# Query weights split between the decay levels, four value pages in homes of their own, and part of the next head's first stage behind the sample's scores

## What was changed

It does four things in the mixer. (1) The split of weight unit 5 moves: ACT does it, with the copy of one column in front of it, after level 3's exponential instead of after level 6's, and DVE does its half before the decay products instead of after five of the seven levels of them. (2) Value rows 0 to 3 get homes of their own in every head and their copies no longer wait for key slots; rows 4 to 7 go to slots 0 to 3. (3) The next head's last `first` is cut differently: its second half follows the second group of scores instead of standing ahead of it, and twelve matmuls into an unused bank (`warm`) follow it. (4) The copy of `first` 4 and the split of the next head's unit 2 stand after the copies of key rows 0 and 3 instead of ahead of all.

```diff
-        def v_home(b):
-            return (e["FH"][:, 0:1024], e["S0"], e["RM"][:, 0:1024], e["MK"], e["QH"][:, 0:1024], e["VH"][:, 0:1024],
-                    ring[:, 4 * 1024:5 * 1024], ring[:, 5 * 1024:6 * 1024])[b]
+        def v_home(b, last):
+            own = (accum[:, 0:1024], e["VS"], e["S0"], e["VH"][:, 0:1024])
+            if last:
+                own += (e["FH"][:, 0:1024], e["QH"][:, 0:1024], ring[:, 4 * 1024:5 * 1024], ring[:, 5 * 1024:6 * 1024])
+            return own[b]
...
-                own = v_sem is not None and n >= KV_SLOTS
-                if n >= KV_SLOTS and not own:
-                    eng.wait_ge(kv_used, i * 16 + n - KV_SLOTS + 1)
+                own = n >= NSEQ and (last or row < V_HOMES)
+                if n == NSEQ + 3 and not last:
+                    eng.wait_ge(hg_spilled, 16 * i + 32)
+                    eng.sem_inc(passed, 1)
+                if n >= NSEQ and not own:
+                    eng.wait_ge(kv_used, i * 16 + row - V_HOMES + 1)
                     eng.sem_inc(passed, 1)
...  ACT, head
                     f(t, t, ACT.Exp).then_inc(hg_exp, 1)
-                in_done(i, 7)
-                column(e["KO"], 0)
-                split_in(i, 5)
+                    if lv == 3:
+                        in_done(i, 7)
+                        column(e["KO"], 0)
+                        split_in(i, 5)
...
-                if more:
-                    first(i + 1, 4, 2)
-                    split_in(i, 9)
                 for m in range(NSEQ):
                     act.wait_ge(ktr_done, i * 16 + 2 * m + 1)
...
                     f(k_parts[m % 4][:, 0:512], bank(6), ACT.Copy).then_inc(kta_ok, 1)
+                    if more and m == 0:
+                        first(i + 1, 4, 2)
+                    if more and m == 3:
+                        split_in(i, 9)
...  DVE, head
+                split_w("in", i, 5)
                 v.wait_ge(hg_exp, i * 12 + 4)
...
-                    if lv == 4:
-                        split_w("in", i, 5)
...
-                if more:
-                    split_w("in", i + 1, 2)
                 for m in range(NSEQ):
...
                     v.tensor_copy(k_parts[m % 4][:, 512:1024], bank(7)).then_inc(ktd_ok, 1)
+                    if more and m == 3:
+                        split_w("in", i + 1, 2)
...  PE, head
                     if m % 4 == 3:
-                        if more:
-                            first(i + 1, 5, 2, m - 3, m + 1)
+                        if more and m == 3:
+                            first(i + 1, 5, 2, 0, 4)
...
-                if not more:
+                if more:
+                    first(i + 1, 5, 2, 4, KT)
+                    warm(7, 12)
+                else:
                     warm(2, 16)
...
-                    if more:
-                        kv = [landed(NSEQ + 4 * r + m) for m in range(4)]
+                    if more and r:
+                        kv = [landed(m, 1) for m in range(4)]
                     else:
-                        pe.wait_ge(v_land, 16 * len(SP_PAGES) * NSEQ)
-                        pe.wait_ge(v_odd_land, 16 * len(POOL_PAGES) * NSEQ)
-                        kv = [v_home(4 * r + m) for m in range(4)]
+                        rows = V_HOMES * i + (V_HOMES if more else NSEQ)
+                        pe.wait_ge(v_land, 16 * len(SP_PAGES) * rows)
+                        pe.wait_ge(v_odd_land, 16 * len(POOL_PAGES) * rows)
+                        kv = [v_home(4 * r + m, not more) for m in range(4)]
```

More of the change, by code:

```diff
@@ L36 @@
 KV_SLOTS = 8
+V_HOMES = 4
 K_ORDER = (0, 2, 4, 6, 1, 3, 5, 7)
@@ L199, in trunk_program @@
         e.update(carve((KT + 5) * T, [("P0", T), ("P1", T), ("WT", 1024), ("KV", 3 * 1024),
-                                      ("KTS", 1024), ("WTS", 576)]))
+                                      ("KTS", 1024), ("WTS", 576), ("VS", 1024)]))
         e["QP"] = big[:, 22 * T - 256:22 * T]
@@ L342, in page_row, with load_pages @@
                                    min_val=0, max_val=a["cache_k"].shape[1] - 1) for g in mine]
-        def load_pages(eng, i, mine, land, kept, v_sem=None):
+        def load_pages(eng, i, mine, land, kept, v_sem, last):
             eng.wait_ge(hg_done, i + 1)
@@ L357, in load_pages @@
                     page = kept[row][m] if row < len(kept) else page_row(eng, mine[m:m + 1], row)[0]
-                    home = v_home(row) if own else kv_slot(n)
+                    home = v_home(row, last) if own else kv_slot(n if n < NSEQ else row - V_HOMES)
+                    done = v_sem if own else land[n if n < NSEQ else row - V_HOMES]
                     eng.dma_start(home[:, g * P:(g + 1) * P],
                                   cache[bass.ds(page, 1), :, bass.ds(i, 1), :].rearrange("a p b d -> p (a b d)")
-                                  ).then_inc(v_sem if own else land[n % KV_SLOTS], 16)
+                                  ).then_inc(done, 16)
         block = ctx.enter_context(nc.Block())
@@ L396, in load_kv @@
                     sp.dma_start(heads_out[i], e["VH"][:, 0:T]).then_inc(hg_spilled, 16)
-                load_pages(sp, i, SP_PAGES, kv_land, sp_kept, None if i < HEADS - 1 else v_land)
+                load_pages(sp, i, SP_PAGES, kv_land, sp_kept, v_land, i == HEADS - 1)
             load_in(0, range(7))
@@ L607, in head @@
                         pool.drain().then_inc(x_whole, 1)
-                load_pages(pool, i, POOL_PAGES, kv_odd_land, pool_kept, v_odd_land if last else None)
+                load_pages(pool, i, POOL_PAGES, kv_odd_land, pool_kept, v_odd_land, last)
             with pool.Fori(0, HEADS - 1) as i:
@@ L2113, in scores, with landed @@
                     last.then_inc(qk_done, 1)
-                def landed(n):
+                def landed(s, v=0):
                     for land, mine in ((kv_land, SP_PAGES), (kv_odd_land, POOL_PAGES)):
-                        pe.wait_ge(land[n % KV_SLOTS], 16 * len(mine) * (2 * i + n // KV_SLOTS + 1))
-                    return kv_slot(n)
+                        pe.wait_ge(land[s], 16 * len(mine) * ((2 * i if s < NSEQ - V_HOMES else i) + v + 1))
+                    return kv_slot(s)
                 def keys(m):
```

## The computation

```python
def even_mixer(x, hg_s0, past_k, past_v, lb, lam, lam_init, W, j):
    proj = x @ W['w_in_even'][j]
    hq, hf, hi, hg, dq, dk, dv = jnp.split(proj, IN_SPLITS, axis=-1)
    o_h, s_hg = hgrn2_mix(hq, hf, hi, hg, lb, W['hg_norm_g'][j], hg_s0)
    ...
    if past_k is None:
        o_d = diff_attn_prompt(q, k, v, lam)
    else:
        k_all = jnp.concatenate([past_k.astype(k.dtype), k], axis=1)
        v_all = jnp.concatenate([past_v.astype(v.dtype), v], axis=1)
        o_d = diff_attn_block(q, k_all, v_all, past_k.shape[1], lam)
    o_d = (rms_norm(o_d, W['da_norm_g'][j]) * (1.0 - lam_init)).reshape(B, L, DA_WIDTH).astype(x.dtype)
    out = jnp.concatenate([o_h, o_d], axis=-1) @ W['w_out_even'][j]
    return out, s_hg, k, v
```

## The kernel as it stood

| | us |
|---|---|
| median of 3 runs | 4051.43 (4050.46 to 4055.07) |
| the profiled execution's own time | 4042.49 |
| its span | 4041.0 |
| PE busy in the span | 3698.5 (92%) |
| DVE busy | 1705.0 (42%) |
| ACT busy | 1201.1 (30%) |
| POOL busy | 349.0 (9%) |
| mean granted PE clock, share of full speed | 0.965 |

### One profiled run, no edit

The page is one execution under the profiler, slowest core; times in us unless marked ns, Lnnn a source line. Parts: engine busy times, 40 slices in busy tenths (PEclk is TensorE's granted clock), DMA queues, the critical chain, the costliest instruction groups (busy, mean ns, idle before and its releaser), DMA issues.

```text
span 4041.0 us, 83290 instructions
## 1 busy us (share of the span) xinstructions
PE 3698.5 (92%) x35949; PEld 3406.8 (84%) x35949; DVE 1705.0 (42%) x2323; ACT 1201.1 (30%) x1752; POOL 349.0 (9%) x497
## 2 busy tenths in 40 slices
PE   7979797889999999989999788888879999999989
PEld 7767676778999999988799666666668999999988
DVE  4545454546322222363523355555436322222362
ACT  4242424233212111131222255455424212121141
POOL 2111111311000000011300011111101000000010
PEclk9989898999999999999999798999989999999999
DMA  2322222231111111101222100011011111111102
GB/s 89 86 69 86 69 86 69 63 104 35 44 44 46 42 48 42 59 27 38 65 89 89 58 28 27 27 30 47 7 40 32 48 42 48 42 45 45 53 27 71
DMA packets 314174, 212.64 MB, mean 53 GB/s; under 512 B 26472, under 2 KB 298526, under 8 KB 313822
## 3 DMA queue, kind: packets, MB, share of 16 engines
q1 hardware_dynamic: 300144, 172.01, 14.3%
q0 software_dynamic: 9152, 21.77, 1.9%
q10 hardware_dynamic: 4526, 13.66, 0.9%
HBM read 177.00 MB, written 30.38 MB: 51 GB/s over the span
## 4 chain that ended last, share of the span: by engine, by line
PE 72%; DVE 10%; issue 7%; ACT 4%; DVEq 2%; SPq 2%; ACTq 1%; POOLq 1%; DMA 1%; POOL 0%; PEld 0%; PEldq 0%
PE ps L1947 71%; ACT big L739 2%; DVE big L1265 1%; SPq L359 1%; DVE xa L1571 1%; DVE big L1701 1%; SPq L341 1%; ACT ring L739 1%; DVEq L1276 1%; DVE h_hi L1265 1%; DVE ring L1265 1%; POOLq L607 0%; DVE big L1468 0%; ACTq L881 0%; PE ps L2521 0%
## 5 line engine op out<-in xcount | busy, mean ns | idle before, releaser
L1947 PE MATMUL ps<-h_hi,wparts 128*128 128x364 f32 (+1 forms) x4800 | 981.7, 330 | 10.0 <-DVE h_lo L1265 8.8
L1947 PEld LDWEIGHTS ps<-h_hi,wparts 128*128 128x128 f32 x4800 | 823.7, 188 | 13.0 <-issue 11.8
L1947 PE MATMUL ps<-x_hi,wparts 128*128 128x364 f32 (+1 forms) x3552 | 732.9, 330 | 1.5 <-ACT accum L739 1.5
L1947 PE MATMUL ps<-x_lo,wparts 128*128 128x364 f32 (+1 forms) x3264 | 676.0, 330 | 19.5 <-DVE h_hi L1265 16.4
L1947 PEld LDWEIGHTS ps<-x_hi,wparts 128*128 128x128 f32 x3552 | 611.4, 188 | 2.9 <-ACT accum L739 2.1
L1947 PEld LDWEIGHTS ps<-x_lo,wparts 128*128 128x128 f32 x3264 | 560.5, 188 | 24.6 <-issue 14.9
L739 ACT ACTIVATE wparts<-ring 128x1024 fp32r<-128x1024 f32 x220 | 221.4, 1009 | 839.9 <-PE ps L1947 821.7
L1947 PE MATMUL ps<-h_lo,wparts 128*128 128x364 f32 (+1 forms) x2016 | 460.9, 329 | 0.0
L739 ACT ACTIVATE big<-ps 128x360 f32<-128x360 f32 (+11 forms) x356 | 208.7, 616 | 822.3 <-PE ps L1947 485.0
L1265 DVE TENSOR_TENSOR wparts<-ring,wparts 128x1024 fp32r<-128x1024 f32 x220 | 256.6, 1166 | 393.3 <-ACT wparts L739 375.4
L1947 PE MATMUL ps<-big 64*64 64x64 f32 (+7 forms) x7160 | 321.1, 265 | 62.3 <-ACTq L881 23.1
(11 more groups left out here) (254 smaller groups left out, 3500.9 us busy)
## 6 DMA issues: line engine op xcount, KB each, us to landing
ring<-in_mlp_up SPq DMA_DIRECT2D x64, 512.0 KB, 4.0
ring<-in_mlp_down SPq DMA_DIRECT2D x64, 512.0 KB, 3.7
ring<-in_w_in_even SPq DMA_DIRECT2D x28, 512.0 KB, 5.0
rkv_scratch<-big ACTq DMA_DIRECT2D x24, 544.0 KB, 2.7
big<-rkv_scratch SPq DMA_DIRECT2D x24, 544.0 KB, 5.0
big<-in_cache_k SPq DMA_DIRECT2D x160, 64.0 KB, 1.9
big<-in_cache_v SPq DMA_DIRECT2D x150, 64.0 KB, 1.9
ring<-in_ple_gate SPq DMA_DIRECT2D x16, 512.0 KB, 3.7
```

The source lines that it names most:

```text
L1947: return pe.matmul(out, lhsT, rhs, start=start, stop=stop, skip_group_check=True)
```

## Measured

The kernel now needs 1.3% less time.

The changed kernel takes 3999.18 us (median of 4 runs, 3994.07 to 4007.20) against 4053.01 us for the kernel before: ratio 0.9869, 95% interval [0.9848, 0.9891]. Measured again on another chip it took 4004.18 us against 4049.74, ratio 0.9886 [0.9870, 0.9903]. So it gains 46 to 54 us, where 28 were forecast. The profiled execution took 4007.20 us, 35.3 us less than the one of before: that one lay 10.5 us under its median, this one 8.0 us over it.

A forecast was written before the change was run, and what follows sets the result against it. PE was taken to set the order in the first mixer's four heads, its short idle times being the gain. 11.5 + 6 + 5 + 6 + 3, about 31 us, was kept as 28: 4023 us, range 4009 to 4038.

The forecast's parts named there:

- The clock: Behind the softmax wait, first mixer: clock holds more often, up to 2 us at eighteen small matmuls, 3 counted over three heads.
- The wait for value copies: First mixer, three heads: PE's 11.5 us of waits for value copies should vanish, as copies are issued well before needed.
- ScalarE's copy and split ahead of the key rows: Second key row, first mixer: ACT's copy and weight split no longer hold it up; longest wait 2.1 us, about 5 in all.
- The late half of unit 5: Unit 5, first mixer: its late low half costs PE 11.0 us over four heads; 6 taken, as ACT's bank clearing follows.
- Half of a stage moved into the softmax wait: Softmax wait, first mixer: half of a `first` moves into it, 2.2 us in each of three heads, about 6 in all.
- The added matmuls running over: Softmax wait, three heads: the twelve matmuls may overrun it a little, allowed for in the 3 us counted for the clock.
- Waits that go may uncover others behind them: Whole sum: vanished waits may expose others behind them, so about 31 us is cut to 28.
- The feared loss: Rival, first mixer: no higher clock, matmuls overrun, early copies slow DVE's prompt softmax; near 4062 us; slower by over 0.2%: 0.04.

## Looking back

### Why the forecast had the direction right and the size too small

The main cause of the measured gain: PE's short waits in three heads of the first mixer went, and the slow clock behind them with them, and the homes for four value rows took away a wall (a landing that a faster PE only waits longer for) that would have swallowed most of it. The first MLP matmul starts 54.9 us earlier (957.3 instead of 1012.2 us): PE is idle 38.7 us less ahead of it and busy 16.2 us less, at a mean granted clock of 0.97 instead of 0.94. With the value rows put back into the key slots, and the rest of the change kept, it starts at 994.0 us, PE waits 31.0 us for value copies, and the kernel takes 4029.65 instead of 3999.18 us.

The forecast summed 31 us and kept 28. Measured in all three heads of the two profiled executions, the terms below add up to some 54 us in the mixer; the second layer's mixer gave 17.8 of them back.

- **The clock, counted as 3 us over three heads. This step failed most: it measured 16.** The forecast looked at the 18 small matmuls behind the softmax wait alone. They fell from 4.08 us to 2.15 or 2.16 in each head, 5.8 us in three. The 128 value products behind them fell from 7.67, 7.33 and 7.56 us of work, not counting the wait between them, to 4.06 in each head, 10.4 us in three; the forecast put these at nothing. The granted clock in the first head was 0.50 to 0.53 in both groups before and 1.00 after.
- **The wait for value copies, counted as 11.5 us.** It went entirely, as said. But 11.5 us was what the wait cost a PE that came late. The copies start when the first key rows are read and are then issued one after another (SP's 40 took 44.7 us in the first head before, 41.3 with the rows back in the key slots), so a PE that is faster behind that point only waits longer: 31.0 us with the value rows back in the key slots. Added alone to the old kernel, the homes brought the mixer only 4 us. The forecast had taken the wait away together with the rest, so its sum was not hurt by this, but the price said nothing about the part's worth within the change.
- **ScalarE's copy and split ahead of the key rows, counted as 5 us.** Key rows 0 to 3 took 3.2, 2.3 and 4.6 us less, 10 us in three heads; putting this work back ahead of the key rows alone cost 14.2 us. The forecast priced the one wait of 2.1 us and not VectorE's 0.95 us and the slower transposes behind both (1.93 us for eight instead of 1.13).
- **The late half of unit 5, counted as 6 us of 11.0.** The stretch around its product took 4.4, 5.6 and 0.7 us less, 10.7 us in three heads. ScalarE's clearing of the banks does still hold PE, as the forecast said (1.88 us in the first head), but the product behind it also runs faster (12.26 instead of 13.67 us). Putting this split back to its late place alone cost 11.9 us in the mixer and 8.3 us in the kernel's time. The direction was right, the size too small.
- **Half of a stage moved into the softmax wait, counted as 6 us.** 2.1 us in each head: right.
- **The added matmuls running over.** They overran the softmax by 0.3 us (from the scores' end to the small matmuls 4.58 instead of 4.30 us in the first head), as said.
- **"Waits that go may uncover others behind them", for which 3 us were taken off.** In the mixer one group of waits grew: PE's waits for ScalarE's clearing and copies, unit 5's among them, from 8.4 to 12.6 us in all, which the forecast had allowed for with unit 5. What else was given back came from code that did not change: the second layer's mixer grew from 1040.9 to 1058.7 us. Its waits that nothing in the trace releases grew from 12.3 to 19.6 us, and PE was busy 925.7 instead of 912.3 us at a clock of 0.94 instead of 0.95. In all six kernels with 36 matmuls added ahead of it this stage took 1051.6 to 1058.7 us, and in the four with none 1034.1 to 1040.9. With 64 added it took 1041.3 us and the kernel 3986.61 us.
- **The feared loss**, that earlier copies would slow the prompt's softmax, did not come: in the first head, from the issue of the head's spill (the store of its recurrence's output) to the first key row it took 43.40 us before (159.23 to 202.63) and 43.47 after (158.67 to 202.14). The early copies came near the end of this stretch, from 185.6 us on by POOL and from 195.5 by SP.

The Trainium skill, "TensorE: Matmul & The Clock Gate", section "HAM oscillation — how this bites in real kernels", describes a kernel whose waits between groups of matmuls let the clock fall, so that each group begins slow. This case's traces agree: behind a wait of 2.27 us the 18 matmuls took 4.08 us, with the wait filled 2.15. They also show that it need not: with the twelve matmuls moved from the wait to the program's start, they took 2.26 us behind a wait of 2.26 us in two heads of three.

Open: the two profiled executions differ by 35.3 us and the medians by 46 to 54. The profiled execution of before lay 10.5 us under its median and the one of after 8.0 us over it; which stages make the difference in the other executions is not traced.

### What to carry to other kernels

Price a wait of PE with the work behind it: read how long the matmuls after it take at either clock level, and add that to the wait. A wait for a transfer whose issue has a pace of its own is a wall, and what it costs today can be less than what it costs once the work ahead gets faster (11.5 and 31.0 us here); ask when the last copy lands, not how long PE stands. And look at the stages that a change did not touch: here as many matmuls in another place, or 28 more, moved an unchanged stage by some 16 us.

### What the runs showed that was not expected

- The place of unchanged code in PE's instruction stream went with a difference of 17 us: the second layer's mixer took 1058.0 us with 36 added matmuls against 1041.3 with 64, with 18.8 and 10.0 us of waits that nothing releases. The kernels took 4004.18 and 3986.61 us on two chips (ratios 0.9886 and 0.9850), their traced executions 4005.12 and 3994.93.
- Those waits end 2.2 to 3.0 us after a transfer of the instruction queue begins, all but a few of 0.3 us or less.
- The same 2.26 us wait lets the clock fall in one head and not in the next (4.08 us and 2.26 us for the same 18 matmuls in one execution). With nothing added in the wait the first layer's mixer took from 964.4 to 981.8 us in three traces. With the twelve matmuls in it, it was 957.3 to 961.8 us in three traces.
